# LayerNorm scale and shift folded into the modulation or applied later, and combine gathers issued tile by tile

## The diff under test

- After the mixer X is left normalized without scale and shift. VectorE folds the LayerNorm's rows into the modulation's (in the first two tiles), so that H2 is one multiplication and one addition, both on VectorE. The first half's statistics are taken before the second half arrives.
- X gets this LayerNorm's scale and shift later, ten operations on VectorE between the routing and the first expert.
- After layer 0's experts X is not scaled and shifted at all: the rows are folded into layer 1's modulation columns, and TensorE and ScalarE wait for the normalized tiles (`ln_scaled`). The residual of layer 1 applies them to X, two operations for each tile.
- After layer 1's experts the shift row is added by VectorE.
- The combine's gathers are issued so that the second gather of a tile follows two first gathers, and GpSimd's powers for the statistics come after all gathers.
- The rows for the combine are loaded by SyncE's queue, and ScalarE has a Silu of one column after the routing's ranks.

```diff
@@ SyncE, ahead of the loop over the experts
+                    if l and u == 1:
+                        sp.wait_ge(out_used, 4 * TILES - 1)
                     load_expert(u, slice(u, u + 1))
+                sp.wait_ge(ln_done, TILES * (l + 1))
+                for j, r in enumerate((mod_dram[l, 0, 5 * D:6 * D], mod_dram[l, 1, 5 * D:6 * D], ins["ln_g"][l, 1], ins["ln_b"][l, 1])):
+                    sp.dma_start(BC[:, j, :], r.partition_broadcast(P)).then_inc(bc5_loaded, 16)
@@ GpSimd
             def residual_tiles(l):
-                for it in range(TILES + 1):
-                    if it < TILES:
-                        roots(2 * l, [it])
-                    if it:
...
-                        pool.wait_ge(h2_scaled, TILES * l + t + 1)
-                        pool.tensor_tensor(H2[:, t, :], H2[:, t, :], BC2[:, min(t, 1), :], ALU.add).then_inc(h2_ready, 1)
+                roots(2 * l)
...
-                for c in range(2):
-                    for t in range(TILES):
-                        if c:
-                            pool.wait_ge(yg_gathered[t], 32 * l + 16)
-                        pool.indirect_dma_start(YG[:, t, :], None, yg_dram,
...
-                for it in range(TILES + 2):
-                    if it < TILES:
-                        roots(2 * l + 1, [it])
-                    if it >= 2:
-                        pool.wait_ge(ln_gained, TILES * l + it - 1)
-                        pool.tensor_tensor(X[:, it - 2, :], X[:, it - 2, :], BC[:, 3, :], ALU.add).then_inc(ln_done, 1)
+                def fetch(c, t):
+                    if c:
+                        pool.wait_ge(yg_gathered[t], 32 * l + 16)
+                    pool.indirect_dma_start(YG[:, t, :], None, yg_dram,
+                                            bass.IndirectOffsetOnAxis(ap=IDX[:, c, t:t + 1], axis=0),
+                                            compute_op=(ALU.bypass, ALU.add)[c]).then_inc(yg_gathered[t], 16)
+                fetch(0, 0)
+                fetch(0, 1)
+                for t in range(TILES):
+                    fetch(1, t)
+                    if t + 2 < TILES:
+                        fetch(0, t + 2)
+                roots(2 * l + 1)
@@ ScalarE
                 act.activation(RK, b[:, 0:160], ACT.Copy).then_inc(unit_out, 1)
+                act.activation(t4[:, 0:1], eps[:, 0:1], ACT.Silu)
@@ VectorE, def residual(l)
                 for t in range(TILES):
                     v = min(t, 1)
+                    if l:
+                        done(tt(X[:, t, :], X[:, t, :], XROWS[:, 0, :], ALU.mult))
+                        done(tt(X[:, t, :], X[:, t, :], XROWS[:, 1, :], ALU.add))
                     for n in range(2):
...
                         done(stt(X[:, t, c], X[:, t, c], ALPHA, YO[n], ALU.mult, ALU.add), out_used)
-                    layer_norm(2 * l, t)
-                    dve.wait_ge(bc2_loaded, 64 * (l + 1))
-                    done(stt(H2[:, t, :], BC2[:, 2 + v, :], 1.0, X[:, t, :], ALU.add, ALU.mult), h2_scaled)
+                        statistics(t, [n])
+                        if t < 2 and n == 0:
+                            if t == 0:
+                                dve.wait_ge(bc2_loaded, 64 * (l + 1))
+                            done(stt(FOLD, BC2[:, 2 + t, :], 1.0, BC[:, 3, :], ALU.add, ALU.mult))
+                            done(tt(BC2[:, t, :], BC2[:, t, :], FOLD, ALU.add))
+                            done(stt(BC2[:, 2 + t, :], BC2[:, 2 + t, :], 1.0, BC[:, 2, :], ALU.add, ALU.mult))
+                    dve.wait_ge(rstd_ready, 2 + TILES * 2 * l + t)
+                    done(ts(X[:, t, :], X[:, t, :], bnag[:, t, 0:1], lnr[:, t:t + 1], ALU.subtract, ALU.mult))
+                    done(tt(H2[:, t, :], X[:, t, :], BC2[:, 2 + v, :], ALU.mult))
+                    done(tt(H2[:, t, :], H2[:, t, :], BC2[:, v, :], ALU.add), h2_ready)
@@ VectorE, def dve_moe(l), after the routing
                 done(dve.tensor_copy(IDX[:, :, :], slotf.rearrange("p (c t) -> p c t", c=2)), slots_cast)
+                for t in range(TILES):
+                    done(tt(X[:, t, :], X[:, t, :], BC[:, 2, :], ALU.mult))
+                    done(tt(X[:, t, :], X[:, t, :], BC[:, 3, :], ALU.add), ln_done)
+                if l == 0:
+                    dve.wait_ge(lnt_loaded, 32)
+                    dve.wait_ge(unit_out, unit_no[("modT", 1, 3)] + 1)
+                    shift, scale = MODT[1][:, :, 0:2], MODT[1][:, :, 2:4]
+                    g, b = (LNT[:, n, :].unsqueeze(2).to_broadcast([P, KT, 2]) for n in range(2))
+                    done(tt(LNS, scale, b, ALU.mult))
+                    done(tt(shift, shift, LNS, ALU.add))
+                    done(tt(scale, scale, g, ALU.mult))
@@ VectorE, the combine
-                    if it >= 2:
+                    if l and it >= 2:
                         t = it - 2
                         dve.wait_ge(ln_scaled, TILES * l + t + 1)
-                        done(tt(X[:, t, :], X[:, t, :], BC[:, 2, :], ALU.mult), ln_gained)
+                        done(tt(X[:, t, :], X[:, t, :], BC[:, 2, :], ALU.mult))
+                        done(tt(X[:, t, :], X[:, t, :], BC[:, 3, :], ALU.add), ln_done)
@@ TensorE, the input of layer 1
             for t in range(TILES - 1):
-                pe.wait_ge(ln_done, TILES + t + 1)
+                pe.wait_ge(ln_scaled, t + 1)
                 transposes_of_x(1, t)
...
             qkv_product(2, 0)
-            pe.wait_ge(ln_done, 2 * TILES)
+            pe.wait_ge(ln_scaled, TILES)
             transposes_of_x(1, TILES - 1)
```

More of the change, by code:

```diff
@@ L32 @@
 BANKS = 8
-SMALLS = 2440
+SMALLS = 2456
 C_ID, C_FLIP, C_UPI, C_LOI, C_ONES = range(5)
@@ L443, in build @@
         SINK = small(HC)
+        LNT = small(2 * KT).rearrange("p (n k) -> p n k", n=2)
+        LNS = zabs[:, 0:2 * KT].rearrange("p (k v) -> p k v", k=KT)
+        FOLD = SLOTS[:, 2, 5120:6144]
+        XROWS = SLOTS[:, 1, 4096:6144].rearrange("p (r c) -> p r c", r=2)
         QR = Z[:, 10240:15360].rearrange("p (t c) -> p t c", t=TILES)
@@ L526, in build @@
         ln_done = sem("ln_done")
-        h2_scaled = sem("h2_scaled")
+        lnt_loaded = sem("lnt_loaded")
         h2_ready = sem("h2_ready")
@@ L551, in build @@
         ln_scaled = sem("ln_scaled")
-        ln_gained = sem("ln_gained")
+        xrows_loaded = sem("xrows_loaded")
+        bc5_loaded = sem("bc5_loaded")
         ye_stored = [sem(f"ye_stored{n}") for n in range(3)]
@@ L789, in _ @@
             for t in range(TILES):
-                sp.wait_ge(ln_done, 3 * TILES + t + 1)
+                sp.wait_ge(ln_done, 2 * TILES + t + 1)
                 dst = outs[0][0] if t == 0 else outs[1][0, (t - 1) * P:t * P, :]
@@ L829, in _ @@
                            allow_slow_non_contiguous=True).then_inc(state_loaded, 16)
+            pool.dma_start(LNT[:, 0, :], ins["ln_g"][0, 1].rearrange("(k p) -> p k", p=P),
+                           allow_slow_non_contiguous=True).then_inc(lnt_loaded, 16)
+            pool.dma_start(LNT[:, 1, :], ins["ln_b"][0, 1].rearrange("(k p) -> p k", p=P),
+                           allow_slow_non_contiguous=True).then_inc(lnt_loaded, 16)
             pool.dma_start(GAIN[:, 0, :], ins["mlstm_norm_g"][0].partition_broadcast(P)).then_inc(gain_loaded, 16)
@@ L922, in residual_tiles @@
             def residual_tiles(l):
-                for it in range(TILES + 1):
-                    if it < TILES:
-                        roots(2 * l, [it])
-                    if it:
-                        t = it - 1
-                        if t == 0:
-                            pool.wait_ge(bc2_loaded, 64 * (l + 1))
-                        pool.wait_ge(h2_scaled, TILES * l + t + 1)
-                        pool.tensor_tensor(H2[:, t, :], H2[:, t, :], BC2[:, min(t, 1), :], ALU.add).then_inc(h2_ready, 1)
+                roots(2 * l)
             def mod_row(l, v, m):
@@ L949, in pool_moe @@
                     pool.dma_start(h2_dram[t * P:(t + 1) * P, :], H2[:, t, :]).then_inc(h2_stored, 16)
-                pool.wait_ge(ln_done, TILES * (2 * l + 1))
-                load_bc([mod_row(l, 0, 5), mod_row(l, 1, 5), ins["ln_g"][l, 1], ins["ln_b"][l, 1]])
                 pool.wait_ge(unit_out, unit_no[("tok", l)] + 1)
@@ L992, in pool_moe @@
                     pool.wait_ge(ye_stored[u], 16 * tiles_in(u) * (l + 1))
-                for c in range(2):
-                    for t in range(TILES):
-                        if c:
-                            pool.wait_ge(yg_gathered[t], 32 * l + 16)
-                        pool.indirect_dma_start(YG[:, t, :], None, yg_dram,
-                                                bass.IndirectOffsetOnAxis(ap=IDX[:, c, t:t + 1], axis=0),
-                                                compute_op=(ALU.bypass, ALU.add)[c]).then_inc(yg_gathered[t], 16)
-                for it in range(TILES + 2):
-                    if it < TILES:
-                        roots(2 * l + 1, [it])
-                    if it >= 2:
```

(32 more changed lines are left out.)

## What the kernel has to compute

```python
for l in range(DEPTH):
    hs = xs * (1 + ms[1]) + ms[0]
    ys = mixer(hs, ...)
    xs = _layer_norm(DN_ALPHA * xs + ms[2] * ys, ln_g[l, 0], ln_b[l, 0])
    h2 = xs * (1 + ms[4]) + ms[3]
    xs = _layer_norm(DN_ALPHA * xs + ms[5] * _hier_moe(h2, *moe_w), ln_g[l, 1], ln_b[l, 1])
# the prompt rows (xp) go the same way with their own modulation mp
# _layer_norm(x, g, b) = (x - mean) / sqrt(var + eps) * g + b
```

## Baseline

| | |
|---|---|
| median of 3 runs | 1915.07 us (1911.06 to 1917.36) |
| profiled execution, its own time | 1911.47 us |
| its span | 1909.6 us |
| TensorE matmul busy | 1608.9 us (84%) |
| VectorE busy | 642.3 us (34%) |
| ScalarE busy | 467.9 us (25%) |
| GpSimd busy | 287.8 us (15%) |
| mean granted TensorE clock | 0.913 |

### One profiled run, no edit

How to read it: one execution, slowest core, us unless ns; L and a number is a source line. 1 busy time by engine, 2 the same in 40 slices (tenths; PEclk the granted TensorE clock), 3 DMA queues, 4 the chain that set the end, 5 groups by cost and what they waited for, 6 DMA issues and landing times. The chain is left out here.

```text
span 1909.6 us, 19915 instructions
## 1 busy us (share of the span) xinstructions
PE 1608.9 (84%) x7254; PEld 1003.4 (53%) x7263; DVE 642.3 (34%) x1263; ACT 467.9 (25%) x1031; POOL 287.8 (15%) x358
## 2 busy tenths in 40 slices
PE   3899998999899898995999917998999986999950
PEld 0464786566488785353444403336887463444420
DVE  0101366326444455643111134123443562111107
ACT  1311110122354441121111104115555011111111
POOL 1000110000154332121111033000000121111024
PEclk9999887999999998986999967997999976999985
DMA  9223400341110014255899756441002061999943
GB/s 298 89 89 104 172 1 0 105 142 65 43 45 23 1 45 175 90 185 211 297 335 336 273 124 218 151 157 64 1 1 96 15 225 62 326 333 334 340 165 97
DMA packets 127171, 278.66 MB, mean 146 GB/s; under 512 B 19232, under 2 KB 21492, under 8 KB 126956
## 3 DMA queue, kind: packets, MB, share of 16 engines
q1 hardware_dynamic: 110508, 217.96, 32.5%
q0 software_dynamic: 15328, 55.35, 9.0%
q10 hardware_dynamic: 1248, 4.19, 0.6%
HBM read 244.64 MB, written 32.84 MB: 145 GB/s over the span
## 5 line engine op out<-in xcount | busy, mean ns | idle before, releaser
L2519 PE MATMUL PS<-SLOTS,Z 128*128 128x512 f32 x576 | 260.0, 605 | 26.2 <-DMA SLOTS<-in_w_down 22.0
L2519 PEld LDWEIGHTS PS<-SLOTS,Z 128*128 128x128 f32 x576 | 108.5, 193 | 157.8 <-issue 155.1
L2109 PE MATMUL PS<-HT,SLOTS 128*128 128x320 f32 x640 | 174.7, 434 | 0.0
L2109 PEld LDWEIGHTS PS<-HT,SLOTS 128*128 128x128 f32 x640 | 120.9, 190 | 51.8 <-issue 2.6
L2450 PE MATMUL PS<-SLOTS,HT 128*128 128x512 f32 x320 | 141.4, 600 | 1.5 <-ACT HT L1452 1.5
L2538 PE MATMUL PS<-SLOTS,Z 128*128 128x512 f32 x288 | 130.1, 594 | 4.4 <-DVE Z L1914 4.4
L2119 PE MATMUL PS<-SLOTS,HT 128*128 128x512 f32 x240 | 110.0, 617 | 3.8 <-issue 3.8
L1910 DVE TENSOR_TENSOR Z<-Z,PS 128x256 f32<-128x256 f32 x36 | 15.2, 421 | 281.6 <-ACT Z L1335 281.6
L2593 PE MATMUL PS<-SLOTS,HT 128*128 128x512 f32 x240 | 108.4, 607 | 0.0
L2450 PEld LDWEIGHTS PS<-SLOTS,HT 128*128 128x128 f32 x320 | 60.6, 192 | 75.1 <-issue 73.3
L2538 PEld LDWEIGHTS PS<-SLOTS,Z 128*128 128x128 f32 x288 | 52.2, 191 | 57.4 <-issue 54.1
(11 more groups left out here) (395 smaller groups left out, 2416.4 us busy)
## 6 DMA issues: line engine op xcount, KB each, us to landing
SLOTS<-in_w_mod SPq DMA_DIRECT2D x24, 2048.0 KB
SLOTS<-in_w_gate SPq DMA_DIRECT2D x36, 1024.0 KB
SLOTS<-in_w_up SPq DMA_DIRECT2D x36, 1024.0 KB
SLOTS<-in_w_down SPq DMA_DIRECT2D x36, 1024.0 KB
expert_rows<-Z SPq DMA_DIRECT2D x36, 512.0 KB, 12.5
SLOTS<-in_w_in_even SPq DMA_DIRECT2D x8, 2048.0 KB
SLOTS<-in_w_qkv_odd SPq DMA_DIRECT2D x3, 2048.0 KB
h_rows<-Z POOLq DMA_DIRECT2D x10, 512.0 KB, 7.5
```

Source lines behind the costliest of these rows:

```text
L2109: i = pe.matmul(b[:, 0:320], w[:, k, m * P:(m + 1) * P], HT[:, k, 320 * h:320 * h + 320], start=(k == 0), stop=(k == KT - 1))
L2519: x = pe.matmul(PS[:, 2 + u, :].rearrange("p (m c) -> p m c", m=2), XGT[:, u, k, :], w[:, :, k, :], start=(k == 0), stop=(k == KT - 1))
```

## Measured

The kernel now needs 0.84% less time.

| | before | changed |
|---|---|---|
| median of 5 runs | 1912.92 us (1910.65 to 1917.36) | 1899.02 us (1890.40 to 1902.77) |
| ratio to before, 95% interval | | 0.9916 (0.9895 to 0.9936) |
| span of the profiled execution | 1909.6 us | 1898.5 us |
| GpSimd busy | 287.8 us | 249.1 us |
| VectorE busy | 642.3 us | 652.7 us |

The change makes the kernel faster, by 13.9 us between the medians and by 12 to 20 us by the interval (0.0064 to 0.0105 of 1912.9). Where that lies is read from the starts of the same operations in the two timelines. A half tile is 512 columns of a tile, taken at VectorE's first operation on the mixer's output for it; the "cast of the slots" is the last operation of the routing. "Last expert" is VectorE's start on the last expert's rows, "second product" the evacuation of layer 1's second attention product, "last addition" the end of the last operation on X.

The account below looks back on a forecast made before the run. The prediction saw the gain in the serial combines, where TensorE waits for VectorE's chain, with routers mostly bound by TensorE's own work. Routers 5 + end 8.5 + layer 0's combine 15 - deferred operations 2 = 26.5 us: 1888 us, range 1876 to 1904.

Parts of the forecast that it names:

- Routers: Both layers' routers: TensorE waits for GpSimd's additions only 3.5 us in layer 0 and 1.5 in layer 1; 5 us gained together.
- Deferred operations: Before the first expert: ten operations, 12.3 us, fit VectorE's idle 17.22 us; 2 us lost for both layers beside GpSimd's gathers.
- Gathering tile by tile: Combine at the end: VectorE starts perhaps 5 us earlier, but powers waiting behind all gathers take 2 back.
- way to slower: Deferred operations stall the first experts' gathers, second gathers wait a full round trip, combines gain nothing: about 1925 us; slower 0.04.
- Combine of layer 0: After layer 0, TensorE's 53.9 us wait shrinks: scale and shift vanish, a tile costs VectorE about 4.4 us, not 7.9; 15 us.
- 17 were forecast for the chain: Combine of layer 0: the chain alone gains 17 us, of which the prediction counted 15.
- caution that the weights may arrive last: Combine of layer 0: layer 1's weights, loaded after the gathers, may arrive last; hence 15 us counted, not the chain's 17.
- End: Last combine: chain from 39.85 to 34.4 us without GpSimd's additions, 5.4 less; with the earlier start, 8.5 us in all.
- The Silu: ScalarE's added Silu: worth nothing.

## Review

### Why the prediction was right about the direction and a factor of two off in the size

The predicted 1888 us (1876 to 1904) held the measured 1899.02 in its range, but of a gain forecast as 26.5 us half came: 13.9 us between the medians. The main cause of the gain is that the serial chains that TensorE waits for became shorter, as LayerNorm's scale and shift and GpSimd's additions left them. In the profiled executions the two routers together took 9.6 us less (44.7 to 36.9 and 44.6 to 42.8 us from the last half tile to the cast of the slots), and the stage from layer 0's last expert to layer 1's second product 6.9 us less (80.5 to 73.6). With the gathers issued as before and everything else as changed, TensorE's first product of layer 1 came 25.9 us after VectorE's first operation of the combine instead of 38.4: 12.5 us are the shorter chain itself. How they divide between VectorE's multiplications by the scale row and GpSimd's additions wasn't separated there. The end of the kernel adds 6.9 us, and there GpSimd's additions are what cost: with the gathers issued as before, the last chain took 35.6 us and the program ended 3.0 us behind it; with the shift row added by GpSimd again, 40.1 and 8.0 us.

- **Routers, forecast 5 us, the waits of 3.5 and 1.5.** Right that only the wait counts, as TensorE is busy with the other tiles; the term was undersized. In layer 0 the profile shows a granted clock of 0.77 before and 1.00 after for the same work: before, TensorE ran sixteen router products in 1.86 us, waited 3.53 us, and then took 6.85 us for the last thirty-two, at a granted clock of 0.50, the lower of its two levels (1.2 GHz), against 3.65 us at 2.4 GHz in the changed kernel. That second part is not secure: in the kernel with only the gathers issued as before, and in the one that besides requests layer 1's first weights early, the clock fell although TensorE did not wait for H2, and the stage took 39.2 and 39.1 us. So 5.5 to 7.8 us are the gain in layer 0. With the modulation's shift added to H2 by GpSimd again the last H2 tile came 3.0 us later, 9.8 us after the last half tile instead of 6.8 (13.0 before); TensorE waited 0.29 us, and the kernel was no slower (1895.9 us, one run). So the rest of the shortening is enough by itself. Whether GpSimd's additions leaving would have been enough too is open: the fold wasn't undone by itself.
- **Deferred operations, forecast to fit, minus 2 us for both layers.** They fit, and VectorE is still idle for 6.75 us ahead of the first expert. The loss was undersized: the first gather reached TensorE 1.9 and 2.0 us later, 3.9 in all. With the operations moved behind the first experts, GpSimd's one-element operation fell from 1.18 back to 0.19 us and the gather came as before (5.0 and 5.3 us), which shows the cause. That kernel took 1905.0 us all the same: the rows for the combine were requested among the experts' weights in it, and TensorE waited 3.65 and 5.47 us for an expert's weights behind them. The Trainium skill's page "SBUF — State Buffer", section "SBUF: two separate sides", calls the pair of ports that VectorE and GpSimd share an exclusive lock, held for the whole instruction by whichever starts first, an operation of VectorE with two SBUF inputs among them; the 1.18 us beside a 1.22 us operation of VectorE with two such inputs, which had started 0.09 us earlier, agree.
- **Gathering tile by tile, forecast 3 us at the end (5 earlier, 2 given back).** This step failed. VectorE did start 3.4 to 3.9 us earlier, but four of the five second gathers waited for a first one to land (2.39, 3.12, 1.09 and 1.99 us at the end), so that three round trips stood in a row, the powers on GpSimd came behind the last of them, and VectorE waited 3.4 and 3.8 us for the first power and 0.4 and 0.9 us for the second tile. With the gathers as before and everything else as changed the kernel took 1891.4 us (ratio 0.9849, 0.9805 to 0.9893), 2.5 us less at the combine of layer 0 and 1.2 at that of layer 1. Over the profiles the stage from layer 0's last expert to the second product took 71.9, 73.6 and 74.6 us in three kernels with the tile-by-tile order and 68.8 and 71.1 us in two with that of before. The prediction's way to slower had named this round trip, and the deferred operations' hold on the first gathers; both occurred, at 3.7 us (2.5 and 1.2) and 3.9 us in these profiles, and not at the size of the whole gain.
- **Combine of layer 0, forecast 15 us; 6.9 came.** TensorE started layer 1's first product 49.7 us after the last expert instead of 61.3: 11.6 us earlier, where 17 were forecast for the chain. Then the prediction's caution that the weights may arrive last, for which it took 2 us off, came true and was undersized: 4.7 us were given back between the first and the second product, 3.0 of them a wait for the modulation's weights, which are requested behind the gathers, the rest a slower pace of TensorE's products. With the first weights requested ahead of the gathers that gap closed (10.1 us), but VectorE started the combine 6.4 us later, and the stage took 75.7 us; with the gathers' order of before and the early weights together the stage took 71.0 us, as with that order alone (71.1). Whichever transfers were asked for first, the stage lost at one end at least what it won at the other, so the transfers and no longer VectorE's chain alone set it.
- **End, forecast 8.5 us; 6.9 came, by other terms.** The chain itself was forecast to shrink from 39.85 to 34.4 us. The stretched operations went (3.25 to 1.23 us), and with the gathers as before it measured 35.6 us, but in the changed kernel the waits for the powers filled it up again, to 40.2. What was gained is the earlier start, 3.4 us, and 3.9 us behind the last addition, which no step of the prediction had; that the sum came near the forecast is luck.
- **The Silu, forecast as nothing.** Right by the timelines, though it was not taken out alone. In the kernel before, ScalarE's table load already stood behind a copy and ahead of a wait for TensorE, 7.57 us long; in the changed kernel the load is gone from there and the wait is 9.76 us.

```profile
890.73 1.28 ACT L1335 ACT_TABLE_LOAD   x1
899.58 0.38 ACT L1335 ACTIVATE Z<-PS 128x256 f32<-128x256 f32 x1 [7.57 <-PE PS L2519]
```

The routers, the first gathers, the combines and the end together gained 19.5 us in the profile; the span fell by 11.1, since the rest was 8.4 us longer in that execution (3.0 us at the start alone, which ranges from 753.7 to 765.3 us over seven profiles of this code).

### What to carry to other kernels

When a change shortens a chain, look for what else the next stage waits for: here the transfers behind the chain bounded the gain, and asking for them earlier only moved the wait. A transfer that must wait for another's landing belongs in a queue in which something else fills the round trip, and short operations that another engine needs should not stand behind such waits in an in-order queue. Bulk work put into an engine's idle gap is free only if it does not hold up a neighbour that is on the path in that gap.

### What the runs showed of the hardware that was not expected

A kernel that ends with an addition on GpSimd took longer to end: 6.9 and 8.0 us from the last addition to the end of the span in the two profiles with GpSimd last, 3.0 to 3.1 us in the six with VectorE last, with the same 2.3 us for the last store. The difference is a wait at the program's end for TensorE's sequencer, 4.1 and 5.1 us against 0.2 us in the changed kernel; why it is long when GpSimd ends last is open.
